# The large area of on-chip tiles begins 64 bytes further on, at a multiple of 128 bytes

## The edit

The area behind the small vectors starts at the next multiple of 128 bytes. Its first address was a multiple of 64 and is now 64 bytes higher, and with it every tile in it.

```diff
+LINE = 128
...
-        arena = place[0]
+        arena = place[0] + (-place[0]) % LINE
```

## What the kernel has to compute

```python
h = modulate(rms_norm(x, ffn1_norm[l]), sh1, sc1)
x = x + 0.5 * g1[:, None, :] * swiglu(h, ffn1_w1[l], ffn1_w3[l], ffn1_w2[l])   # D_FF = 2816
h = modulate(rms_norm(x, mix_norm[l]), sh2, sc2)
z = h @ w_in[l]                       # then the two mixer groups
x = x + g2[:, None, :] * (jnp.concatenate([o_hg, o_rg], axis=-1) @ w_out[l])
h = modulate(rms_norm(x, ffn2_norm[l]), sh3, sc3)
x = x + 0.5 * g3[:, None, :] * swiglu(h, ffn2_w1[l], ffn2_w3[l], ffn2_w2[l])
return rms_norm(x, final_norm)
```

## The kernel as it stood

| | |
|---|---|
| measured time, median of 3 (lowest to highest) | 1021.06 us (1019.78 to 1021.74) |
| span of the profiled execution | 1018.0 us |
| TensorE matmul busy | 996.2 us, 98% |
| VectorE, ScalarE, GpSimd busy | 747.5, 506.2, 227.3 us |
| chain of waits: TensorE's share | 90% |
| matmuls with forms and whi or wlo | 3 lines x432 |
| matmuls with hhi or hlo and hix or lox | 3 lines x288 |
| matmuls with ghi or glo and whi or wlo, 512 columns for the most part | 3 lines x384 by the profile's count |

### One profiled run, no edit

How to read it: one execution, slowest core, us unless ns; L and a number is a source line. 1 busy time by engine, 2 the same in 40 slices (tenths; PEclk the granted TensorE clock), 3 DMA queues, 4 the chain that set the end, 5 groups by cost and what they waited for, 6 DMA issues and landing times.

```text
span 1018.0 us, 18544 instructions
## 1 busy us (share of the span) xinstructions
PE 996.2 (98%) x6942; PEld 867.3 (85%) x6942; DVE 747.5 (73%) x1039; ACT 506.2 (50%) x690; POOL 227.3 (22%) x191
## 2 busy tenths in 40 slices
PE   8999999999999999999999989999999999999997
PEld 6779999999888888786677767878999999988887
DVE  6778778777787868779899995566778777683334
ACT  5545444455332134578977973465444444433221
POOL 0024453543112301100100000202444544200100
PEclk9999999999999999999999999999999999999999
DMA  9557667674788836421121202235676676552322
GB/s 353 211 171 205 167 201 182 180 211 149 254 284 288 309 103 234 154 83 62 63 84 43 83 23 81 86 119 142 167 214 185 177 213 166 186 180 89 104 83 84
DMA packets 63190, 162.21 MB, mean 159 GB/s; under 512 B 5440, under 2 KB 7760, under 8 KB 63008
## 3 DMA queue, kind: packets, MB, share of 16 engines
q1 hardware_dynamic: 44720, 110.79, 30.4%
q0 software_dynamic: 18416, 50.68, 20.3%
HBM read 159.36 MB, written 2.10 MB: 159 GB/s over the span
## 4 chain that ended last, share of the span: by engine, by line
PE 90%; DVE 4%; ACT 3%; issue 2%; DMA 1%; SPq 0%; DVEq 0%; ACTq 0%
PE psum L1889 15%; PE psum L1891 15%; PE psum L1890 15%; PE psum L1961 12%; PE psum L1963 12%; PE psum L1962 12%; PE psum L2219 1%; PE psum L2256 1%; PE psum L2262 1%; PE psum L2190 1%; PE psum L2107 1%; PE psum L2192 1%; PE psum L2191 1%; PE psum L2276 1%; DVE wlo L1107 1%
## 5 line engine op out<-in xcount | busy, mean ns | idle before, releaser
L586 ACT ACTIVATE whi<-raw 128x1024 fp32r<-128x1024 f32 x92 | 97.2, 1057 | 227.7 <-PE psum L1891 211.0
L1107 DVE TENSOR_TENSOR wlo<-raw,whi 128x1024 fp32r<-128x1024 f32 x94 | 117.7, 1253 | 120.9 <-ACT whi L586 120.6
L1891 PE MATMUL psum<-ghi,wlo 128*128 128x512 f32 (+2 forms) x384 | 143.7, 374 | 0.0
L1890 PE MATMUL psum<-glo,whi 128*128 128x512 f32 (+2 forms) x384 | 143.4, 373 | 0.0
L1889 PE MATMUL psum<-ghi,whi 128*128 128x512 f32 (+2 forms) x384 | 143.0, 373 | 0.0
L1889 PE MATMUL psum<-hhi,whi 128*128 128x512 f32 x320 | 130.8, 409 | 2.0 <-DVE wlo L1107 1.3
L1891 PE MATMUL psum<-hhi,wlo 128*128 128x512 f32 x320 | 125.0, 391 | 0.0
L1890 PE MATMUL psum<-hlo,whi 128*128 128x512 f32 x320 | 124.9, 390 | 0.0
L1961 PE MATMUL psum<-forms,whi 128*128 128x256 f32 x432 | 121.1, 280 | 0.0
L1962 PE MATMUL psum<-forms,whi 128*128 128x256 f32 x432 | 120.5, 279 | 0.0
L1963 PE MATMUL psum<-forms,wlo 128*128 128x256 f32 x432 | 120.5, 279 | 0.0
(11 more groups left out here) (270 smaller groups left out, 2349.4 us busy)
## 6 DMA issues: line engine op xcount, KB each, us to landing
raw<-wu SPq DMA_DIRECT2D x96, 512.0 KB, 3.4
ada<-wada POOLq DMA_DIRECT2D x56, 512.0 KB, 5.1
sraw_a<-ws SPq DMA_DIRECT2D x36, 512.0 KB, 6.1
raw<-ws SPq DMA_DIRECT2D x36, 512.0 KB, 6.1
sraw_b<-ws SPq DMA_DIRECT2D x36, 256.0 KB, 3.9
sraw_a<-ws POOLq DMA_DIRECT2D x18, 512.0 KB, 6.0
raw<-ws POOLq DMA_DIRECT2D x18, 512.0 KB, 5.9
early<-wada SPq DMA_DIRECT2D x16, 512.0 KB, 15.3
```

What stands on the lines that cost most here:

```text
L586: nc.scalar.activation(whi[:, slot, :], raw[:, slot, :], ACT.Copy).then_inc(hi_done, 1)
L1107: nc.vector.tensor_tensor(wlo[:, slot, :], raw[:, slot, :], whi[:, slot, :], ALU.subtract).then_inc(lo_done, 1)
L1890: nc.tensor.matmul(dst, a, rlo, start=False, stop=False)
L1891: return nc.tensor.matmul(dst, b, rhi, start=False, stop=stop)
```

## Expected

The prediction took TensorE to bound the kernel, busy for 996.2 of 1018.0 us with back-to-back matmuls. Terms of about +5, +3 and -1.5 us gave net about +6.5 us and a forecast of 1027.5 us, range 1018 to 1031.

## On the chip

Change in run time: +0.76%.

The changed kernel takes 1028.7 us (median of 4, 1027.45 to 1028.99) against 1021.4 us for the kernel before, measured beside it. The ratio is 1.0076 (95% interval 1.0062 to 1.0091): 0.76% slower, some 7 to 8 us. The span of the profiled execution went from 1018.0 to 1027.3 us.

The account below looks back on a forecast made before the run.

Parts of the forecast that it names:

- Hhi with hix, +5 us forecast: 256-column matmuls of tokens hhi with weight sums hix: 864 go from 114 to 120 ns, about +5 us.
- Forms with whi, +3 us forecast: 256-column matmuls of summed tokens forms with weights whi: 1296 go from 118 to 120 ns, about +3 us.
- Ghi with whi, -1.5 us forecast: 512-column matmuls of gated tokens ghi with weights whi: some 1000 at 1 to 2 ns less, about 1.5 us back.
- The other engines count for nothing: VectorE, GpSimd and DMA queues may shift by some per cent; TensorE hardly waits for them, so nothing is counted.
- The rival, 1013 us: Feed-forward matmuls: 120 ns comes from product place, aligned operands run at 114; 8 us saved; faster by over 0.2%: chance 0.17.

## Looking back

### Why the prediction was right, and where its steps were not

A pair is named by its tokens and its weights, hi and lo parts together: hhi, forms (summed) and ghi (gated) are tokens, whi and hix (sums) are weights. Its step is the time from the start of one of its matmuls to the next; its distance is where the tokens begin minus where the weights begin.

**The time and the direction.** 1027.5 us were forecast (1018 to 1031), slower with a chance of 0.68; 1028.7 us were measured, ratio 1.0076. The path was as forecast: the change runs the same instructions, but TensorE's back-to-back matmuls, which set the kernel's end, follow each other more slowly. The cause is that the moved tiles begin at other distances from the operands they are paired with; the prediction had another condition, that a pair is slow when both operands begin on a multiple of 128 bytes. TensorE is busy for 1006.4 us in place of 996.2, and the mean steps times their counts come to 8.9 us of the 9.3 by which the profiled span grew. Putting back the weight sums hix and lox alone took 0.44 of the 0.76 percentage points away (1023.79 us), the gated tokens ghi and glo alone 0.28 (1025.93 us), the summed tokens forms alone 0.41 (1023.57 us). These three add up to more than 0.76, 1.13: putting back only one of forms and hix also gave forms with hix a distance that it has in neither kernel, and its 432 matmuls became 1.5 ns shorter in the one case and 6 ns in the other, about 3 us together.

**Hhi with hix, +5 us forecast.** The step was to go from 114 to 120 ns, that of hhi with whi, because both operands would then lie on multiples of 128. It went to 118.9, and 864 matmuls cost 4.1 us, a fifth less. With only hix and lox put back the step was 113.6 ns again, so the move of these tiles is the cause. But the reason given for the size does not hold: hhi and whi begin a multiple of 1024 bytes apart, hhi and hix now 128 past one, and that these two distances have nearly the same step at 256 columns (119.6 and 118.9 ns) was luck. Nor is being unlike within 128 bytes enough for 114 ns: with hix and lox 64 bytes further on than in the changed kernel, at -192 from hhi, the step was 117.8 ns.

**Forms with whi, +3 us forecast.** It was to go from 118 to 120 and went from 117.9 to 118.7: 1.0 us. The term was mis-sized threefold. The 120 ns came from a pair at the distance 0, and this pair went from +64 to 128. Why it stayed at 118.7 is open: in the kernel with only hix and lox 64 bytes further on, the same pair took 119.9 ns at the same distance.

**Ghi with whi, -1.5 us forecast.** This step failed, in its sign. The prediction took "both begin on a multiple of 128" for one condition, and so gave ghi with whi the 227 ns that hhi with whi has. But after the change ghi and whi too begin 128 bytes past a multiple of 1024 apart. The distance modulo 256 is then not that of hhi with whi, and neither is the step: 232.4 ns against 228.9 before, +3.4 us on the 960 matmuls of 512 columns and +0.3 on the 192 of 256. With ghi and glo alone put back the step was 228.9 again. That the area's 64 odd bytes plus 64 more leave it 128 off the front tiles could be read from the tile sizes. The forecast total came close partly by luck, because this error, 5 us, and the two oversized terms, together 3 us, in part offset each other: +6.5 us forecast, +8.9 by the steps.

**The other engines count for nothing.** That held: GpSimd's busy time changed by 9 us and VectorE's by 4, and TensorE's longest waits stayed (3.9 and 3.3 us in sum, 4.0 and 3.3 before).

**The rival, 1013 us.** It held that the 120 ns of hhi with whi belong to its place as the first of the seven products and not to addresses, so that aligned operands would all run at 114 ns. It is wrong. With forms alone moved back, forms with hix, never faster than 119 ns before, ran at 113.4; with whi, wlo and the small vectors alone moved by 64 bytes, the product in the first place ran at 114.7 in place of 119.6.

**What alignment itself does: nothing here.** With every tile 64 bytes further on, none of them at a multiple of 128, the kernel took 1028.65 us with the same step for each pair. The change gained nothing for its multiples of 128 and paid for the distances. The prediction's condition was on the absolute place of the two tiles, and this run shows that it is not that.

The Trainium skill, "TensorE: Matmul & The Clock Gate", section "Back-to-back issue gap", gives as the gap of a matmul by itself 262 cycles for 256 moving columns and 518 for 512 at full clock, by estimate 109 and 216 ns. For a sustained stream of weight loads and matmuls it gives about 131 ns at 512 columns. The steps here, at a granted clock of 0.99 or more, are 113.4 to 120.0 and 226.7 to 233.4 ns: 4 to 11 and 11 to 18 ns over the first figures, and far over the 131 ns, so the measurement decides. Of that overrun, the distance moves up to 6 ns. The same page, in the section "Step-by-step: what each phase is for", says that TensorE reads moving data and weights through two independent ports, so that loading the next weights takes no read bandwidth from the running matmul. The runs do not agree as far as the step goes: with hix and lox alone put back, the step of hhi with hix fell from 118.9 to 113.6 ns. A conflict between the two reads would fit that (each weight load starts with the matmul ahead of it, in the records), but no run shows where they would meet; the runs show only that their addresses matter to each other.

### What to carry to other kernels

Where matmuls run back to back, the step from one start to the next is the thing to read, pair by pair, with the operands' addresses beside it: a shift of 64 bytes moved it by up to 6 ns in 120, and 864 matmuls at 5 ns are 4 us. What counts is where tokens begin against the weights they meet, modulo 256 bytes, not whether either is aligned; a shift of one area changes some pairs for the better and others for the worse, and 256 and 512 columns want different distances. Compare candidates by measured time, over several executions, since a distance that is fast at one moment may not stay so.

### What the runs showed of the hardware

Mean steps by distance (where the tokens begin minus where the weights begin, modulo 256), over all kernels of this study, in ns:

| columns | 0 | +64 | 128 | -64 |
|---|---|---|---|---|
| 256 | 119.0 to 120.0 | 117.3 to 118.1 | 118.7 to 120.0 | 113.4 to 114.8, or 116.0 to 117.8 where all pairs have it |
| 512 | 228.2 to 228.3 (226.7 in the up projections' plain part) | 228.9 to 229.1 | 232.2 to 232.4 | 233.0 to 233.4 |

- The distance that is best at 256 columns is the worst at 512.
- That the distance counts modulo 256 rests on two sights at 256 columns: -192 gave 117.8 ns like +64, and not the 113.6 of -64; tokens 128 ahead and 128 behind gave 118.7 and 118.9 ns. At 256 columns the steps at 0, +64 and 128 lie only 1 to 2 ns apart, little more than the 1.2 ns by which untouched pairs moved; -64 alone stands out.
- At -64 and 256 columns two steps exist, about 113.5 and 117.8 ns, in one execution and for one pair; the step changed behind short interruptions (four small matmuls, waits of 1.5 and 0.4 us), and once, at the change from 512 to 256 columns, without one. Where the matmuls just before had another distance the fast one was entered every time (in all stretches but the two of the up projections' start with whi moved, which follow 512-column matmuls at -64: one took 118 ns, one 114); where all had -64 the slow one mostly stayed. Why that is so stays open, and so does the 1.2 ns by which untouched pairs moved.
- The step at 512 columns did not change with DMA traffic: 228.9 ns at a DMA share of 0.81 and of 0.36.
